# Two-block kernel: the scatter-adds of the second block's gates packed into spare lanes, sparse row steps on another schedule

**Profiler page.** How to read it: one execution, slowest core, us unless ns; L and a number is a source line. 1 busy time by engine, 2 the same in 40 slices (tenths; PEclk the granted TensorE clock), 3 DMA queues, 4 the chain that set the end, 5 groups by cost and what they waited for, 6 DMA issues and landing times.

```text
span 2857.8 us, 39630 instructions
## 1 busy us (share of the span) xinstructions
PE 2757.6 (96%) x15369; PEld 2437.0 (85%) x15369; DVE 1988.9 (70%) x2637; ACT 1254.0 (44%) x1411; POOL 718.3 (25%) x516
## 2 busy tenths in 40 slices
PE   9999999999999999999999999998099999999998
PEld 8888888989988889888999999997098888888886
DVE  5658777665666657776799997664187776777766
ACT  4336544544345344554454454443044444433334
POOL 0000024221000000000387877878601000000001
PEclk9999999999999999999999999999599999999999
DMA  6556544567655554444577777766388888888874
GB/s 239 196 198 237 219 148 175 199 210 238 210 185 183 191 206 152 159 163 176 177 230 232 233 232 221 225 211 181 44 318 325 335 332 318 319 319 305 318 253 173
DMA packets 165690, 642.13 MB, mean 225 GB/s; under 512 B 54256, under 2 KB 87152, under 8 KB 94576
## 3 DMA queue, kind: packets, MB, share of 16 engines
q1 hardware_dynamic: 71568, 513.95, 49.8%
q0 software_dynamic: 52224, 84.05, 9.6%
q10 hardware_dynamic: 41792, 42.78, 5.3%
HBM read 612.48 MB, written 26.35 MB: 224 GB/s over the span
## 4 chain that ended last, share of the span: by engine, by line
PE 78%; POOL 14%; issue 3%; DVE 2%; DMA 2%; ACT 1%; ACTq 0%; SPq 0%; DVEq 0%; POOLq 0%
PE bank L1178 24%; PE bank L599 22%; POOL gates_dram L1949 14%; PE bank L604 12%; PE bank L695 11%; PE bank L584 2%; PE bank L928 2%; DMA gates_dram<-R 1%; DVE wlo L2000 1%; PE bank L884 1%; PE bank L793 1%; PE bank L951 1%; ACT whi L1234 0%; PE bank L869 0%; PE bank L772 0%
## 5 line engine op out<-in xcount | busy, mean ns | idle before, releaser
L2000 DVE TENSOR_TENSOR wlo<-raw,whi 128x2048 fp32r<-128x2048 f32 (+1 forms) x482 | 1099.7, 2282 | 618.9 <-ACT whi L1234 615.0
L1234 ACT ACTIVATE whi<-raw 128x2048 fp32r<-128x2048 f32 (+1 forms) x483 | 919.8, 1905 | 1235.8 <-PE bank L599 611.4
L599 PE MATMUL bank<-hT,whi 128*128 128x448 f32 (+1 forms) x3776 | 877.0, 380 | 1.9 <-ACT whi L1234 1.9
L599 PEld LDWEIGHTS bank<-hT,whi 128*128 128x128 f32 x3776 | 691.2, 189 | 87.0 <-ACT whi L1234 2.1
L1949 POOL DMA_INDIRECT gates_dram<-R x256 | 534.1, 2086 | 783.8 <-DVE R L2832 662.4
L604 PE MATMUL bank<-hT,wlo 128*128 128x224 f32 (+1 forms) x3776 | 474.0, 278 | 79.8 <-DVE wlo L2000 79.8
L604 PEld LDWEIGHTS bank<-hT,wlo 128*128 128x128 f32 x3776 | 471.0, 192 | 92.8 <-DVE wlo L2000 80.2
L1178 PE MATMUL bank<-whi,ghi 128*128 128x512 f32 x1008 | 269.7, 389 | 0.7 <-issue 0.6
L1178 PE MATMUL bank<-wlo,ghi 128*128 128x512 f32 x1008 | 269.5, 389 | 0.0
L1178 PE MATMUL bank<-whi,glo 128*128 128x512 f32 x1008 | 269.5, 389 | 0.0
L695 PE MATMUL bank<-whi,hT 128*128 128x512 f32 x1016 | 243.8, 392 | 0.6 <-DVE hT L1989 0.4
(11 more groups left out here) (393 smaller groups left out, 2345.6 us busy)
## 6 DMA issues: line engine op xcount, KB each, us to landing
raw<-stream SPq DMA_DIRECT2D x483, 1024.0 KB, 5.1
gates_dram<-token_scale POOLq DMA_DIRECT2D x128, 128.0 KB, 5.0
R<-gates_dram ACTq DMA_DIRECT2D x128, 112.0 KB, 4.6
R<-cmpw ACTq DMA_DIRECT2D x16, 512.0 KB, 5.3
acts_dram<-R ACTq DMA_DIRECT2D x32, 224.0 KB, 5.8
R<-acts_dram ACTq DMA_DIRECT2D x64, 112.0 KB, 5.3
gates_dram<-R POOLq DMA_INDIRECT x256
xres<-x SPq DMA_DIRECT2D x2, 1024.0 KB, 7.2
```

The source lines that it names most:

```text
L599: return mm(bank[to][:, 0:2 * (T - lo)], whi[t][:, k * P:(k + 1) * P], both_parts, start=(at == 0), stop=(at == KC - 1))
L1234: A(whi[t][:, 0:w], raw[r][:, 0:w], ACT.Copy).then_inc(hi_ready[t], 1)
L2000: V.tensor_tensor(wlo[r][:, 0:w], raw[r][:, 0:w], whi[t][:, 0:w].bitcast(F32), ALU.subtract).then_inc(lo_ready[t], 1)
```

**Old kernel.**

- time, median of 3 (lowest to highest): 2859.08 us (2858.43 to 2860.26)
- profiled execution: its own time, its span: 2859.61 us, 2857.8 us
- PE busy: 2757.6 us (96%)
- DVE busy: 1988.9 us (70%)
- ACT busy: 1254.0 us (44%)
- POOL busy: 718.3 us (25%)

**Reference program.**

```python
def peer_ffn(x, w_q, keys, u, v):                 # x: 256 tokens x 2048
    q = (xt @ w_q).reshape(T, 8, 2, 128)
    scores = jnp.einsum('thpd,pnd->thpn', q, keys)
    s_top, i_top = lax.top_k(scores, 16)
    ...                                           # 16 x 16 sums of the two halves
    s_fin, pos = lax.top_k(cand, 16)
    idx = jnp.take_along_axis(cand_idx, pos, axis=-1)    # 16 of 16,384 experts
    gate = jax.nn.softmax(s_fin, axis=-1)
    ...
        ub = jnp.take(u, ib, axis=0)
        act = gelu(jnp.einsum('thkd,td->thk', ub, xb)) * gb
        vb = jnp.take(v, ib, axis=0)
        return jnp.einsum('thk,thkd->td', act, vb)
```

**Modification.** MOVED_K is 12. The first 32 partitions of block 0 belong to the tokens that go the sparse way, whose entries in the table no slot reads. For each head ScalarE now copies their cells and gates to the lanes' own tiles, and then puts there the last four choices of all 128 tokens of block 1, in four groups of 32, so that block 1 needs 12 adds a head instead of 16. The lanes' 12 small DMAs at slot 70 go, except that the scale is copied by ScalarE. POOL waits for head_moved in place of head_chosen. The row steps were at slots 110, 112, ... 172 and 176, 178, ... 238; they are now at 116, 117, 119, 121, 123, ... 171 and 175, ... 231, nine slots for five steps; the results are folded at 232 instead of 240.

```diff
@@ -77,10 +77,11 @@
 TD = T - SPARSE
 LANE_K = TOPK // LANES
 STEPS = PH * LANE_K
-LANES_AT, INDEX_AT, WEIGH_AT, DOTS_AT = 70, 76, 78, 110
-VALUES_AT = DOTS_AT + 2 * STEPS + 2
-FOLD_AT = VALUES_AT + 2 * STEPS
-STEP_AT = {(DOTS_AT if n < STEPS else VALUES_AT - 2 * STEPS) + 2 * n: n for n in range(2 * STEPS)}
+MOVED_K = TOPK - SPARSE * TOPK // P
+LANES_AT, INDEX_AT, WEIGH_AT, DOTS_AT = 70, 76, 78, 116
+STEP_AT = {DOTS_AT + 9 * n // 5 + (2 if n >= STEPS else 0): n for n in range(2 * STEPS)}
+VALUES_AT = DOTS_AT + 9 * STEPS // 5 + 2
+FOLD_AT = max(STEP_AT) + 1
 FOLDED_AT = {FOLD_AT + 4 + 2 * j: j for j in range(LANES)}
 
 CHOOSE_FIRST = 3
@@ -442,13 +443,14 @@
         x_copied = [sem("x_copied0"), sem("x_copied1")]
         first_half = [sem("first_half0"), sem("first_half1")]
         first_low, x_scaled = sem("first_low"), sem("x_scaled")
-        lanes_in, x_rows_in = x_block
+        x_rows_in = x_block[1]
         norm_in, fold_in = first_half
-        LANES_IN, X_ROWS_IN, NORM_IN, FOLD_IN = 16, 16, 16, 16
+        X_ROWS_IN, NORM_IN, FOLD_IN = 16, 16, 16
         row_in = [sem("row_in0"), sem("row_in1")]
         index_ready, INDEX_READY = first_low, 3
         row_free, ROW_FREE = x_scaled, 8
-        lane_gelu, LANE_GELU = x_copied[0], 4
+        head_moved, HEAD_MOVED = x_copied[0], 4
+        lane_gelu, LANE_GELU = head_moved, HEAD_MOVED + PH
         acts_high, acts_split = ([sem(f"{n}{s}") for s in range(2)] for n in ("acts_high", "acts_split"))
         x3_ready, x3_bank, rstd_ready = (sem(n) for n in ("x3_ready", "x3_bank", "rstd_ready"))
         x3_weighted = [sem("x3_weighted0"), sem("x3_weighted1")]
@@ -1750,6 +1752,19 @@
                 if q == 7:
                     act.wait_ge(gate_arg, h + 1)
                     A(gate_of[:, :, h, :], gate_of[:, :, h, :], ACT.Exp).then_inc(gate_exp, 1)
+                if q == 9:
+                    act.wait_ge(head_chosen, h + 1)
+                    for j in range(LANES):
+                        rows_, ks = slice(j * SPARSE, (j + 1) * SPARSE), slice(j * LANE_K, (j + 1) * LANE_K)
+                        A(cell_lane[rows_, h * LANE_K:(h + 1) * LANE_K], cell_u[0:SPARSE, 0, h, ks], ACT.Copy)
+                        last = A(gate_lane[rows_, h * LANE_K:(h + 1) * LANE_K], gate_of[0:SPARSE, 0, h, ks], ACT.Copy)
+                    last.then_inc(act_step, 1)
+                    act.wait_ge(act_step, 2 + h + 1)
+                    for j in range(LANES):
+                        rows_, ks = slice(j * SPARSE, (j + 1) * SPARSE), slice(j * LANE_K, (j + 1) * LANE_K)
+                        A(cell_u[0:SPARSE, 0, h, ks], cell_u[rows_, 1, h, MOVED_K:], ACT.Copy)
+                        last = A(gate_of[0:SPARSE, 0, h, ks], gate_of[rows_, 1, h, MOVED_K:], ACT.Copy)
+                    last.then_inc(head_moved, 1)
 
             def copy_scores(hp):
 
@@ -1797,16 +1812,10 @@
 
                 act.dma_start(act_tile[:, a, :], acts_dram[j]).then_inc(act_tile_in[a], 16)
 
-            def load_lanes():
-
-                act.wait_ge(head_chosen, PH)
+            def copy_lane_scale():
+
                 for j in range(LANES):
-                    rows_, ks = slice(j * SPARSE, (j + 1) * SPARSE), slice(j * LANE_K, (j + 1) * LANE_K)
-                    act.dma_start(cell_lane[rows_].rearrange("p (h k) -> p h k", k=LANE_K), cell_u[0:SPARSE, 0, :, ks]
-                                  ).then_inc(lanes_in, 16)
-                    act.dma_start(gate_lane[rows_].rearrange("p (h k) -> p h k", k=LANE_K), gate_of[0:SPARSE, 0, :, ks]
-                                  ).then_inc(lanes_in, 16)
-                    act.dma_start(rstd_lane[rows_], rstd[0:SPARSE, 0:1]).then_inc(lanes_in, 16)
+                    A(rstd_lane[j * SPARSE:(j + 1) * SPARSE], rstd[0:SPARSE, 0:1], ACT.Copy)
 
             def load_x_rows():
 
@@ -1817,7 +1826,7 @@
             def lane_work(at):
 
                 if at == LANES_AT:
-                    load_lanes()
+                    copy_lane_scale()
                 if at == LANES_AT + 2:
                     load_x_rows()
                 if at == VALUES_AT - 3:
@@ -1841,7 +1850,7 @@
                 elif 0 <= (slot - 3) // 2 < SPILLED and slot >= 3:
                     spill_pair((slot - 3) // 2)
                 if slot == TILES_AT:
-                    act.wait_ge(scattered, 16 * TB * HK)
+                    act.wait_ge(scattered, 16 * PH * (TOPK + MOVED_K))
                     for q in range(2):
                         act.wait_ge(spilled[q], 16 * (SPILLED // 2))
                 if TILES_AT <= slot < TILES_AT + TILES - 1:
@@ -1943,13 +1952,13 @@
                 pool.wait_ge(zeroed[q], 16 * (NK // 2))
 
             for h in range(PH):
-                pool.wait_ge(head_chosen, h + 1)
+                pool.wait_ge(head_moved, HEAD_MOVED + h + 1)
                 for k in range(TOPK):
-                    for b in range(TB):
+                    for b in range(TB if k < MOVED_K else 1):
                         nc.gpsimd.indirect_dma_start(
                             gates_dram, bass.IndirectOffsetOnAxis(ap=cell_u[:, b, h, k:k + 1], axis=0),
                             gate_of[:, b, h, k:k + 1], None, compute_op=ALU.add).then_inc(scattered, 16)
-                pool.wait_ge(scattered, 16 * TB * TOPK * (h + 1))
+                pool.wait_ge(scattered, 16 * (TOPK + MOVED_K) * (h + 1))
 
             pool.wait_ge(index_ready, INDEX_READY + 1)
             for n in range(2 * STEPS):
@@ -2894,7 +2903,7 @@
                     V.memset(ghi[:, :, 0:SPARSE].bitcast(F32), 0.0)
                     V.memset(glo[:, :, 0:SPARSE].bitcast(F32), 0.0)
                 if at == INDEX_AT:
-                    dve.wait_ge(lanes_in, LANES_IN + 16 * 3 * LANES)
+                    dve.wait_ge(head_moved, HEAD_MOVED + PH)
                     V.tensor_scalar(index_lane, cell_lane, 8, None, ALU.logical_shift_right).then_inc(index_ready, 1)
                 if at == WEIGH_AT:
                     dve.wait_ge(x_rows_in, X_ROWS_IN + 16 * LANES)
```

**Estimate beforehand.** Bound: POOL's 256 scatter-adds ahead of the row gathers stall TensorE 79.77 us; elsewhere in the expert stage TensorE limits. Terms: -79.8 stall, about -3 slow clock, +1 copies, giving 2777 us, 8 in 10 between 2772 and 2793.

**Effect.** Change in run time: -2.7%.

| | before | changed |
|---|---|---|
| time, median (lowest to highest) | 2858.79 us (2858.43 to 2860.26) | 2780.84 us (2780.73 to 2781.21) |
| ratio, 95% interval | | 0.9727 (0.971 to 0.9743) |
| profiled execution, its span | 2859.61 us, 2857.8 us | 2780.73 us, 2778.9 us |
| PE busy | 2757.6 us (96%) | 2757.4 us (99%) |
| PE idle behind the wlo of the first row step | 79.8 us | 4.5 us |

What follows compares the result with a forecast made beforehand.

Steps and rivals of the forecast that it cites:

- TensorE's 79.8 us of idleness at the first sparse row step: Expert stage, first sparse row step: TensorE's stall behind POOL's 256 scatter-adds should vanish whole, -79.8 us.
- the row would lie ready some 13 us before VectorE asks for it: First row step: row there near 1997 us, DVE asks at about 2010.5, so no stall is left.
- An add of POOL costs 2.6 us, so the last of 224 starts near 1988 us.: POOL's scatter-adds: 70/27 = 2.6 us each while DVE works, 224 from 1400.6 us, begun some 5 us late.
- The row is used 8.9 us after the last add starts.: From POOL's last add to the first row step: 8.9 us, so the row is there near 1997 us.
- VectorE asks at 2010.5 us.: First row step six slots of 5.04 us later: DVE asks at about 1980.3 + 30 = 2010.5 us.
- About 3 us for the slow clock behind the stall come back.: TensorE's matmuls behind the stall: about -3 us; 14 took 3.33 us where 16 took 1.94.
- The copies cost 3 to 5 us a head, mostly hidden, 1 us in all.: ScalarE, 16 small copies in each of eight slots, 0.20 us or more each: mostly hidden, 1 us added.
- Denser gathers of rows hide under the slot: Row steps every 1.8 slots: DVE 0.14 us a slot busier, hidden under the 5 us slot.
- the rival: Last stage: denser 1 MB gathers delay the weight stream 0.65 us over 128 slots, giving 2860 us; no separate chance given.

**Why the prediction was right, and where its slack went.**

The prediction put the gain in one place: TensorE's 79.8 us of idleness at the first sparse row step, caused by POOL's 256 scatter-adds standing ahead of the row gathers. This was right, and it is the main cause of the measured 78 us. Without the packing of the adds, but with ScalarE's copies to the lanes and the new step table, the kernel took 2844.4 us; with it 2780.8 us. Those 63.6 us are what 32 fewer adds are worth: TensorE's wait went from 66.7 to 4.5 us. The new step table gives the rest: alone on the kernel before it gave 17.7 us (2860.0 to 2842.4), on top of packing and copies 19.3 us (2800.2 to 2780.8). Packing and copies without it gave 59.9 us (2860.0 to 2800.2), and 59.9 + 17.7 = 77.6 us is what the whole change measured, 78, within 0.4: they add up, because both act on the same wait and it was long enough for both. No run moved the row steps much later without the packing, so it is open how far a schedule alone would have come.

What was wrong is the step that said that the row would lie ready some 13 us before VectorE asks for it, so that the stall would vanish whole. A wait of 8.2 us of VectorE stayed, 4.5 us of it on TensorE. Three terms of that step were mis-sized:

- *An add of POOL costs 2.6 us, so the last of 224 starts near 1988 us.* It started at 2000.5 us, 12.5 us later. The rate was taken from a stretch in which no head ended. Over the whole row of adds, 7 waits for a head's adds to land took 28.9 us; the rest, (2000.5 - 1404.3 - 28.9) / 223, is 2.54 us an add, so the rate itself was fair and the waits at the heads' ends were left out.
- *The row is used 8.9 us after the last add starts.* That was measured in the long stall of the kernel before, with VectorE and the weight stream at rest (rows below). With the stream at work, and VectorE too until it stopped at 2007.0 us, it was 14.7 us (2000.48 to 2015.16): the last add took 3.00 us instead of 1.54, its landing was waited for 4.56 us instead of 1.58, and the first row was used 7.1 us after its gather's start instead of 5.7.
- *VectorE asks at 2010.5 us.* It asked at 2007.0: TensorE no longer lost time at slot 70, where in the kernel before 12 small DMAs kept ScalarE from its rounding for 7.49 us. The prediction had not seen this wait of 1.86 us of TensorE and the slow clock behind it, 3.5 us together.

The kernel before, for the second of these:

```profile
2054.82 1.54 POOL L1949 DMA_INDIRECT gates_dram<-R  x1 [0.30 <-issue]
2057.94 1.02 POOL L1958 DMA_INDIRECT R<-u_rows,R  x1 [1.58 <-DMA gates_dram<-R]
```

Together 12.5 + 5.8 + 3.5 = 21.8 us, which turns 13.5 us to spare into 8.3 short; the trace shows 8.16. So large a miss cost the forecast only 4.5 us, and that is in part luck: 13.5 us of it had been to spare, and TensorE had 3.6 us of work left when VectorE stopped (8.16 against 4.54). With the first row step three slots later still (slot 119) there was no wait, and the kernel took 2774.0 us.

*About 3 us for the slow clock behind the stall come back.* They did not: TensorE's busy time was 2757.6 us before, 2757.4 after, and 2753.8 only where no wait was left. Windows behind the wait, first of the kernel before, then of the changed kernel, each row us, busy us (count) of PE, PEld, DVE, ACT and POOL, granted clock, DMA share, GB/s:

```profile
2070.00:2072.00 2.00, 2.00 (x11) 2.00 (x11) 2.00 (x2) 0.58 (x1) 0.00 (x0) 0.50 0.59 250
2072.00:2074.00 2.00, 2.00 (x9) 1.87 (x9) 2.00 (x2) 0.88 (x1) 0.00 (x0) 0.71 0.00 0
2074.00:2076.00 2.00, 2.00 (x11) 1.82 (x10) 1.81 (x4) 1.04 (x1) 0.94 (x1) 1.00 0.74 238
```

```profile
2020.00:2022.00 2.00, 1.63 (x7) 1.63 (x8) 2.00 (x2) 0.00 (x0) 0.00 (x0) 0.50 0.83 307
2022.00:2024.00 2.00, 2.00 (x11) 2.00 (x11) 1.97 (x5) 0.24 (x1) 0.94 (x1) 0.50 0.37 156
2024.00:2026.00 2.00, 2.00 (x7) 1.78 (x7) 2.00 (x2) 1.71 (x2) 0.00 (x0) 0.50 0.76 176
2026.00:2028.00 2.00, 2.00 (x10) 1.80 (x9) 1.82 (x2) 0.54 (x1) 0.00 (x0) 0.82 1.01 410
2028.00:2030.00 2.00, 2.00 (x18) 1.94 (x17) 2.00 (x2) 0.00 (x0) 0.00 (x0) 1.00 0.95 385
```

In the changed kernel the granted clock is at half, 1.2 GHz, from about 2020 to 2026.7 us, after TensorE had stood still since 2015.8, and back at 2.4 GHz at 2028. The Trainium skill, "TensorE: Matmul & The Clock Gate", Part 1, says that the slow clock is the resting state and that activity releases it; the rows agree. Behind its wait of 4.5 us TensorE worked 6.4 us at the half clock; in the kernel before it was 4.3 us behind the wait of 79.8 (2068.9 to 2073.2 us), and with the packing but the old step table 3.5 us behind a wait of 27.4. So the slow clock behind this wait cost more than before, not less: the first 32 matmuls behind it were 8.5 us of work, against 7.6 in the kernel before and 5.3 at full clock. The busy times are equal because the slow clock of slot 70 went, some 1.5 us.

*The copies cost 3 to 5 us a head, mostly hidden, 1 us in all.* They took 2.5 us a head, hidden wholly: TensorE waited for no rounding in the changed kernel. *Denser gathers of rows hide under the slot*, against the rival that they would slow the weight stream by 0.65 us a slot: the rival did not come. From 2060 to 2760 us, at a mean of 309 GB/s, TensorE waited 1.2 us in all, and not for a weight tile.

The forecast of 2777 us was 3.8 us too low: 4.5 us of the 79.8 stayed and none of the 3 us came; against that, the wait of 1.9 us at slot 70 went unforecast, and the 1 us set aside for the copies was not paid. That makes 4.6 us, of which the median shows 3.8.

**What to carry to other kernels.**

When the chain of one queue decides when a wait ends, count the whole chain: rate times number, and every landing wait inside it. If the consumer is to keep working, take the rate and the last latency from a stretch in which everybody works; those seen during the stall are flattered by it. A wait cut down to 5% can leave the whole price of the slow clock behind it, so the last slots of slack are worth more than their share: here they removed 4.5 us of waiting and 3.6 us of slow matmuls.

**What the runs showed of the hardware.**

The adds keep step with VectorE. Stretches of the kernel before, the adds alone: us, POOL busy (count), clock, DMA share, GB/s:

```profile
1900.00:1960.00 60.00, 48.37 (x23) 1.00 0.67 210
1990.00:2050.00 60.00, 46.31 (x31) 0.51 0.23 3
```

23 adds in 60 us with VectorE and the weight stream at work, 31 with both at rest (one landing wait among them). In the timeline of the kernel before two adds go to a slot of 5.04 us, a short and a long one:

```profile
1961.83 1.54 POOL L1949 DMA_INDIRECT gates_dram<-R  x1 [0.30 <-issue]
...
1962.97 2.29 DVE L2000 TENSOR_TENSOR wlo<-raw,whi 128x2048 fp32r<-128x2048 f32 x1 [1.45 <-ACT whi L1234]
...
1963.67 3.01 POOL L1949 DMA_INDIRECT gates_dram<-R  x1 [0.30 <-issue]
...
1967.89 2.29 DVE L2000 TENSOR_TENSOR wlo<-raw,whi 128x2048 fp32r<-128x2048 f32 x1 [0.72 <-ACT whi L1234]
...
1968.88 2.72 POOL L1949 DMA_INDIRECT gates_dram<-R  x1 [0.30 <-issue]
```

An add that starts while VectorE makes a wlo ends 1.42 us after that wlo ends (1966.68 against 1965.26, and 1971.60 against 1970.18), nearly an add's own 1.54 us: as if it stood still until then. So it is with all 104 adds of this trace that start while a wlo is being made: they take 2.0 to 3.6 us and end 1.41 to 1.45 us after it. Of the 103 that start before a wlo and overlap its start, 95 take at most 1.7 us, with the weight stream just as much at work; the 49 that meet no wlo take 1.54 to 1.56 us. What makes an add long is thus the wlo that it starts in, and not the stream. The Trainium skill, "SBUF — State Buffer", "Who interferes with whom", says that a VectorE instruction with two SBUF inputs contends with a GpSimd instruction that reads SBUF; the rows fit, since this subtraction has two and the add takes its indices from SBUF. That the adds wait for these subtractions is shown by the rows; that a shared way into SBUF is the reason is not shown by any run here.
